# A hybrid decoder layer on eight cores: a sixth place in the weight ring, a changed unit order, attention steps three units apart

## The diff under test

- A place 10 of the ring, overlaying `zn`, `ga` and a little more, from the second unit (`kv1`) on until stream position `zn3`; a place 9, overlaying `gb` and `yo`, from `ga3` until stream position `gb3`. So six places up to `zn3`, five for some units, six again from `ga3`, eight in the middle of the gates and seven from `gb3` on (as many as before there).
- `BETWEEN` puts one more own unit behind `kv7`, `kv8` and `kv9`, two more behind `kv10`: `ga0` to `ga7` stand ahead of `kv11` (`kv11` is unit 57 in place of 52, counted from 0).
- Attention steps three units apart, and all side stages behind `kv11` at smaller `late(n)`. `late(28)` now is the same unit (`a4`) that `late(33)` was, so from `a2` on each stage stands at the unit at which it stood.
- `pooled_hi` and `pooled_lo` move to `gb7`, as place 9 overlays their output. Two exponentials of the sample row move behind the splits of their unit. The `kT` gathers are issued over nine units in place of twelve.

```diff
-R_LATE = 9
+R_LATE = 11
-BETWEEN = (0, 5, 4, 4, 4, 4, 4, 3, 3, 3, 2, 0)
+BETWEEN = (0, 5, 4, 4, 4, 4, 4, 4, 4, 4, 4, 0)
-def ring(order, slots, extra):
+def ring(order, slots, extra, leave=None):
-        free = [s for s, at in extra.items() if at == n] + free
+        free = [s for s, at in extra.items() if at == n] + [s for s in free if (leave or {}).get(s) != n]
-RAW = ring(STREAM, R, {5: AT[("kv", 11)] + 5, 6: AT[("kv", 11)] + 10, 7: AT[("gb", 15)] + 7, 8: AT[("a", 5)] + 9})
+PLACE_ZN, PLACE_GB = 10, 9
+RAW = ring(STREAM, R, {PLACE_ZN: AT[ORDER[1]], PLACE_GB: AT[("w1", 3)] + 6, 5: AT[("kv", 11)] + 5, 6: AT[("kv", 11)] + 10, 7: AT[("gb", 15)] + 7, 8: AT[("a", 5)] + 9},
+           {PLACE_ZN: AT[("zn", 3)], PLACE_GB: AT[("gb", 3)]})
...
+                elif slot == PLACE_GB:
+                    used(sp, ("w1", 3))
...
-                   pace=lambda g: late(3 * g // 4))
+                   pace=lambda g: late(g // 2 + g // 8))
# TensorE
-                (late(8), turn_blocks), (late(11), sample_blocks), (late(15), group_sums),
-                (late(17), lambda: sample_scores(0)), (late(18), sample_window), (late(21), lambda: sample_scores(1)),
-                (late(27), turn_sample), (late(29), lambda: sample_values(0)), (late(31), lambda: sample_values(1)),
-                (late(33), turn_sample_out))
-            for n, stage in ((7, turn_probs), (3, scores), (10, values)):
+                (late(5), turn_blocks), (late(8), sample_blocks), (late(12), group_sums),
+                (late(14), lambda: sample_scores(0)), (late(15), sample_window), (late(17), lambda: sample_scores(1)),
+                (late(23), turn_sample), (late(25), lambda: sample_values(0)), (late(26), lambda: sample_values(1)),
+                (late(28), turn_sample_out))
+            for n, stage in ((6, turn_probs), (3, scores), (8, values)):
                 for t in range(4):
-                    side.setdefault(late(n + 4 * t), []).append(lambda t=t, stage=stage: stage(t))
+                    side.setdefault(late(n + 3 * t), []).append(lambda t=t, stage=stage: stage(t))
# ScalarE
-                (late(0), pooled_hi, queries), (late(2), keep_values), (late(5), block_exp), (late(13), sample_block_exp),
-                (after(("ga", 15), TURN + 1), sigmoid_ga), (late(21), sample_window_exp), (late(23), sample_exp),
+                (late(0), queries), (after(("gb", 3), 4), pooled_hi), (late(2), keep_values), (late(3), block_exp), (late(10), sample_block_exp),
+                (after(("ga", 15), TURN + 1), sigmoid_ga), 
-            behind = stages(*((late(4 + 4 * t), lambda t=t: exps(t)) for t in range(4)))
+            behind = stages(*((late(4 + 3 * t), lambda t=t: exps(t)) for t in range(4)))
+            behind.setdefault(late(17), []).append(sample_window_exp)
+            behind.setdefault(late(19), []).append(sample_exp)
-                for n, stage in ((7, keep_probs), (11, keep_out)):
+                for n, stage in ((6, keep_probs), (9, keep_out)):
# VectorE
-                (late(6), block_weights), (late(9), keep_blocks),
-                (late(12), sample_block_max), (late(14), sample_block_probs), (late(16), rank_blocks),
-                (late(18), choose_blocks), (late(19), lambda: sample_max(0)), (late(20), sample_window_max), (late(22), lambda: sample_max(1)),
-                (late(24), sample_probs), (late(27), keep_turned),
+                (late(4), block_weights), (late(6), keep_blocks),
+                (late(9), sample_block_max), (late(11), sample_block_probs), (late(13), rank_blocks),
+                (late(15), choose_blocks), (late(16), lambda: sample_max(0)), (late(17), sample_window_max), (late(18), lambda: sample_max(1)),
+                (late(21), sample_probs), (late(23), keep_turned),
             for n, stage in ((3, maxima), (5, weigh)):
                 for t in range(4):
-                    side.setdefault(late(n + 4 * t), []).append(lambda t=t, stage=stage: stage(t))
+                    side.setdefault(late(n + 3 * t), []).append(lambda t=t, stage=stage: stage(t))
```

More of the change, by code:

```diff
@@ L214, in build @@
                                               ("yo", [P, 8, 2, NR], F32R), ("pcT", [PBLK, 4, P], F32), ("mask", [P, SEQ], F32))
+        _, raw9 = overlay(("to_gb", [P, 4 * SEQ], F32), ("raw9", [P, XUNIT], F32))
+        _, raw9_r = overlay(("to_gb2", [P, 4 * SEQ], F32), ("raw9_r", [P, XUNIT], F32R))
         _, mask_r = overlay(("to_mask", [P, 4 * SEQ + 16 * NR + 16 * NR + 4 * P], F32), ("mask_r", [P, SEQ], F32R))
@@ L228, in build @@
         xo = sb("xo", [P, KD, 2, NX], F32R)
-        qT, zp, zn, ga = sb("qT", [P, NH, NR]), sb("zp", [P, 8, NR]), sb("zn", [P, 8, NR]), sb("ga", [P, 16, NR])
+        qT, zp = sb("qT", [P, NH, NR]), sb("zp", [P, 8, NR])
+        raw10, = overlay(("raw10", [P, XUNIT], F32))
+        raw10_r, = overlay(("raw10_r", [P, XUNIT], F32R))
+        zn, ga = sb("zn", [P, 8, NR]), sb("ga", [P, 16, NR])
+        pcs8, pcg8, mk, sc32 = sb("pcs8", [8, NBLK]), sb("pcg8", [8, NBLK]), sb("mk", [8, NSEL]), sb("sc32", [8, NSEL])
+        sb("rest10", [P, XUNIT - 24 * NR - 2 * NBLK - 2 * NSEL])
         uT, pa, pb_ = sb("uT", [P, 8, NX]), sb("pa", [P, 2, NX]), sb("pb_", [P, 2, NX])
@@ L242, in build @@
         cmask, cm01 = sb("cmask", [P, PBLK]), sb("cm01", [P, PBLK])
-        pcs8, pcg8, mk, sc32 = sb("pcs8", [8, NBLK]), sb("pcg8", [8, NBLK]), sb("mk", [8, NSEL]), sb("sc32", [8, NSEL])
         pcs, pns = sb("pcs", [NBLK, 8]), sb("pns", [1, 16])
@@ L347, in raw_of @@
             s = RAW[u][0]
-            return (raw[:, s, :] if s < R else (raw5, raw6, raw7, raw8)[s - R][:, :])[:, 0:size_of(u)]
+            return (raw[:, s, :] if s < R else (raw5, raw6, raw7, raw8, raw9, raw10)[s - R][:, :])[:, 0:size_of(u)]
         def low_of(u):
             s = RAW[u][0]
-            return (raw_r[:, s, :] if s < R else (raw5_r, raw6_r, raw7_r, raw8_r)[s - R][:, :])[:, 0:size_of(u)]
+            return (raw_r[:, s, :] if s < R else (raw5_r, raw6_r, raw7_r, raw8_r, raw9_r, raw10_r)[s - R][:, :])[:, 0:size_of(u)]
         def high_of(u):
@@ L860, in pooled_hi @@
                 act.wait_ge(y_done, 1)
+                used(act, ("gb", 3))
                 act.activation(yo[:, :, 0, :], zp[:, :, :], ACT.Copy).then_inc(yh_done, 1)
@@ L925, in _ @@
                 (after(("w1", 3), 1), lambda: sigmoid_hidden(1)), (after(("zn", 7), TURN + 1), sigmoid_z),
-                (late(0), pooled_hi, queries), (late(2), keep_values), (late(5), block_exp), (late(13), sample_block_exp),
-                (after(("ga", 15), TURN + 1), sigmoid_ga), (late(21), sample_window_exp), (late(23), sample_exp),
+                (late(0), queries), (after(("gb", 3), 4), pooled_hi), (late(2), keep_values), (late(3), block_exp), (late(10), sample_block_exp),
+                (after(("ga", 15), TURN + 1), sigmoid_ga),
                 (after(("gb", 15), TURN + 1), sigmoid_gb),
-                (late(34), gated_hi))
-            behind = stages(*((late(4 + 4 * t), lambda t=t: exps(t)) for t in range(4)))
+                (late(29), gated_hi))
+            behind = stages(*((late(4 + 3 * t), lambda t=t: exps(t)) for t in range(4)))
+            behind.setdefault(late(17), []).append(sample_window_exp)
+            behind.setdefault(late(19), []).append(sample_exp)
             for t in range(4):
-                for n, stage in ((7, keep_probs), (11, keep_out)):
-                    side.setdefault(late(n + 4 * t), []).append(lambda t=t, stage=stage: stage(t))
+                for n, stage in ((6, keep_probs), (9, keep_out)):
+                    side.setdefault(late(n + 3 * t), []).append(lambda t=t, stage=stage: stage(t))
                 side.setdefault(after(("b", 2 * t + 1), TURN + 1), []).append(lambda t=t: merged_hi(t))
@@ L1284, in _ @@
                 (after(("gn", 0), 4), dup_gates), (after(("gn", 0), 5), keep_gates), (("kv", 11), pooled),
-                (("kv", 10), sample_queries), (late(0), identity, pooled_lo), (late(1), keep_values), (late(2), block_max),
-                (late(6), block_weights), (late(9), keep_blocks),
-                (late(12), sample_block_max), (late(14), sample_block_probs), (late(16), rank_blocks),
-                (late(18), choose_blocks), (late(19), lambda: sample_max(0)), (late(20), sample_window_max), (late(22), lambda: sample_max(1)),
-                (late(24), sample_probs), (late(27), keep_turned),
-                (late(32), keep_sample_out), (late(33), gate_out), (late(35), gated_lo))
+                (("kv", 10), sample_queries), (late(0), identity), (after(("gb", 3), 4), pooled_lo), (late(1), keep_values), (late(2), block_max),
+                (late(4), block_weights), (late(6), keep_blocks),
+                (late(9), sample_block_max), (late(11), sample_block_probs), (late(13), rank_blocks),
+                (late(15), choose_blocks), (late(16), lambda: sample_max(0)), (late(17), sample_window_max), (late(18), lambda: sample_max(1)),
```

(4 more changed lines are left out.)

## The computation

```
h = x @ w_in + b_in          # columns: pool input u | pool gate zp | q | k,v of 3 branches | gn | zn | gates ga, gb
A = (pool_mix(u) * silu(zp)) @ w_up_pool
B = (nsa(q, kv, cache, sigmoid(gn)) * silu(zn)) @ w_up_nsa     # compressed, selected and window attention
y = layer_norm(ALPHA * x + (sigmoid(ga) * A + sigmoid(gb) * B) @ w_out)
```

## The kernel as it stood

| | |
|---|---|
| time, three runs | median 537.17 us (535.86 to 537.65) |
| profiled execution | 536.02 us, largest span 534.5 us (core 5) |
| spans of the cores 0 to 7 | 523.4, 534.3, 528.6, 516.8, 522.8, 534.5, 517.0, 528.3 us |
| TensorE busy | 507.1 us (95%) |
| VectorE, ScalarE, GpSimd busy | 334.1, 264.8, 128.8 us |
| DMA | 138.31 MB, mean 259 GB/s |

### Its profile

One profiled execution on the slowest core, in us unless ns is written; L12 is line 12 of the kernel. 1 busy time (PEld: TensorE's weight loads), 2 busy tenths in 40 slices (PEclk: granted clock), 3 DMA queues, 4 the chain that ended last, 5 costly groups with the idle time before them and its releaser, 6 DMA issues.

```text
span 534.5 us, 8134 instructions; the slowest of 8 cores (516.8 to 534.5 us)
## 1 busy us (share of the span) xinstructions
PE 507.1 (95%) x3078; PEld 375.3 (70%) x3078; DVE 334.1 (63%) x356; ACT 264.8 (50%) x231; POOL 128.8 (24%) x116
## 2 busy tenths in 40 slices
PE   4999999999999999989999979999999999899992
PEld 3897779888879698878789646664656456456582
DVE  1567543354555544474535778679688748598895
ACT  2465431362543631352342767486447557486660
POOL 0203843011332431111000454414664001000000
PEclk9899998999999999989999999999999999989997
DMA  7997959694968778994965899986779959999931
GB/s 141 312 322 236 320 200 283 210 306 164 286 229 292 238 231 168 287 275 170 225 228 179 257 324 339 332 321 250 248 248 318 355 213 279 328 329 348 374 143 42
DMA packets 24207, 138.31 MB, mean 259 GB/s; under 512 B 4110, under 2 KB 4254, under 8 KB 9890
## 3 DMA queue, kind: packets, MB, share of 16 engines
q1 hardware_dynamic: 19032, 124.09, 71.6%
q0 software_dynamic: 5136, 13.69, 9.2%
HBM read 136.56 MB, written 2.31 MB: 260 GB/s over the span
## 4 chain that ended last, share of the span: by engine, by line
PE 80%; DMA 12%; SPq 2%; ACT 2%; DVE 2%; issue 1%; DVEq 1%; ACTq 0%
PE bank L538 14%; PE bank L539 13%; PE bank L540 13%; DMA raw<-units 9%; PE bank L523 8%; PE bank L524 8%; PE bank L525 8%; DMA raw<-x_all 3%; PE bank L578 3%; SPq L391 2%; PE bank L681 1%; PE bank L707 1%; PE bank L742 1%; PE bank L563 1%; PE bank L654 1%
## 5 line engine op out<-in xcount | busy, mean ns | idle before, releaser
L962 DVE TENSOR_TENSOR raw_r<-raw,hi 128x2048 fp32r<-128x2048 f32 (+2 forms) x116 | 247.9, 2146 | 118.4 <-ACT hi L810 117.7
L810 ACT ACTIVATE hi<-raw 128x2048 fp32r<-128x2048 f32 (+2 forms) x116 | 207.8, 1798 | 141.1 <-DMA raw<-units 111.1
L523 PE MATMUL bank<-xall,hi 128*128 128x256 f32 (+1 forms) x384 | 111.6, 291 | 7.2 <-DVE raw_r L962 6.8
L524 PE MATMUL bank<-xall,hi 128*128 128x256 f32 (+1 forms) x384 | 109.7, 286 | 0.0
L525 PE MATMUL bank<-xall,raw_r 128*128 128x256 f32 (+1 forms) x384 | 109.7, 286 | 0.0
L538 PE MATMUL bank<-hi,xo 128*66 128x512 f32 (+2 forms) x272 | 105.5, 389 | 0.0
L539 PE MATMUL bank<-hi,xo 128*66 128x512 f32 (+2 forms) x272 | 104.2, 385 | 0.0
L540 PE MATMUL bank<-raw_r,xo 128*66 128x512 f32 (+2 forms) x272 | 104.1, 385 | 0.0
L523 PEld LDWEIGHTS bank<-xall,hi 128*128 128x128 f32 x384 | 74.2, 193 | 9.5 <-issue 8.9
L524 PEld LDWEIGHTS bank<-xall,hi 128*128 128x128 f32 x384 | 74.3, 194 | 0.4
L525 PEld LDWEIGHTS bank<-xall,raw_r 128*128 128x128 f32 x384 | 73.9, 192 | 0.0
(11 more groups left out here) (259 smaller groups left out, 575.0 us busy)
## 6 DMA issues: line engine op xcount, KB each, us to landing
raw<-units SPq DMA_DIRECT2D x110, 1024.0 KB, 9.4
raw<-x_all SPq DMA_DIRECT2D x8, 514.0 KB, 13.2
raw<-units SPq DMA_DIRECT2D x8, 256.0 KB, 14.8
raw<-units SPq DMA_DIRECT2D x2, 512.0 KB, 13.2
raw<-x_own SPq DMA_DIRECT2D x1, 640.0 KB, 13.5
gain_b<-ln POOLq DMA_DIRECT2D x1, 528.0 KB, 9.1
shift_b<-ln POOLq DMA_DIRECT2D x1, 528.0 KB, 13.6
xnat<-x_nat POOLq DMA_DIRECT2D x1, 528.0 KB, 18.8
```

The costliest lines, as they stand in the source:

```text
L523: pe.matmul(out, wh, xall[:, 0, k, cols], start=(k == 0), stop=False)
L524: pe.matmul(out, wh, xall[:, 1, k, cols], start=False, stop=False)
L810: act.activation(h, r, ACT.Copy).then_inc(hi_done, 1)
L962: dve.tensor_tensor(lo, r, h.bitcast(F32), ALU.subtract).then_inc(lo_done, 1)
```

## Expected

Core 5, the slowest, was taken to lose some 14 of its 17.5 us against core 6 to TensorE waits and half clock; -0.7 - 3.7 + 0.1 + 0.7 = -3.6 us, from 537.17 to 533.6, range 528.5 to 539.5.

## On the chip

Change in run time: -0.44%.

The changed kernel takes 532.73 us (median of 22 runs, 531.64 at the lowest), beside 535.90 us for the kernel before in as many runs. The ratio is 0.9956, with a 95% interval of 0.9936 to 0.9976: 2.4 us are gained, at least 1.3 and at most 3.4. (The two medians lie 3.2 us apart; the means of the same runs, without one of 584.73 us, 2.5.) The forecast was 533.6, reckoned from 537.17, the median of the three runs shown. By its time it was met within 0.9 us, but its gain, 3.6 us or 0.67%, is more than the interval allows: a part of the agreement comes from the base, which was 1.3 us too high. The execution profiled after took 531.96 us (536.0 before).

What follows compares the result with a forecast made beforehand.

Steps and rivals of the forecast that it cites:

- W1: TensorE's 0.74 us wait ahead of `kv2`, for VectorE's split: would go, -0.7 us (bounds -0.74 and 0).
- W3: 3.28 us wait at 315 to 318, turning `ga4`-`ga7`: becomes 3.4 behind `kv11`, slow clock stays, +0.1 (-5.0 to +1).
- W2: 2.10 us wait at 228 to 230, turning `zn0`-`zn3`: goes with 1.58 us of slow clock, -3.7 us.
- rival A: Earlier loads behind `kv11` make W3 go too, with its slow clock: 528.6 us, chance 0.20.
- Further steps: Attention steps after the first and the sample row: margins mostly hold, `sample_probs` nearer `turn_sample`, +0.7 us for all.
- W4: 3.02 us wait at 466 to 469, turning `b2`-`b3` at `b5`, half clock behind: unchanged, 0.
- B: Nothing gained: W2 moves to `kv9` or `zn7`, or 3.1 us behind `kv11` comes as two waits; 537.5 us, chance 0.20.
- C: Slower: attention steps don't fit into three units, TensorE waits 1.3 us twice, half clock behind three waits; 541.3 us, chance 0.18.

Runs made afterwards that it cites:

- third set: Slowest of cores 0 to 3: kernel before 533.1 us, change 529.9, without place 10 532.9, old unit order 534.9, kernel before with place and late norm loads 524.5.

## Review

### Why the prediction was right, and where it wasn't

On core 5 the prediction can be followed step by step. Its change of -4.3 us stands against a sum of -3.6, but that is in part luck: W1 missed by 0.8 us one way and W3 by 0.7 us the other, and they paid for each other. Where the prediction went wrong is in taking core 5's sum as the gain of the metric, which was 2.4 us and not 3.6.

**W1 (-0.7): missed.** `kv2` still waits, 0.53 us, and a wait of 0.28 us came at 46.5. The load was issued earlier, as said, but did not land earlier against TensorE. The chains of waits of core 5, before and then after:

```profile
48.46 7.43 DMA raw<-units
```

```profile
43.67 10.84 DMA raw<-units
```

Issued 4.8 us sooner, it took 3.4 us longer and landed 1.4 us sooner, and TensorE was ready for `kv2` 1.2 us sooner too. It is what the prediction said of W3, that an earlier issue only waits longer in a full queue, and did not ask of W1. Term: 0.1 in place of -0.7.

**W2 (-3.7): right, place and size on core 5.** ScalarE's timeline of the changed kernel, core 5, behind `kv8`:

```profile
219.07 1.92 ACT L820 ACTIVATE hi<-raw 128x2048 fp32r<-128x2048 f32 x1 [10.68 <-DMA raw<-units]
...
222.37 1.91 ACT L820 ACTIVATE hi<-raw 128x2048 fp32r<-128x2048 f32 x1 [1.03 <-DMA raw<-units]
```

and two units of the compression's first layer in TensorE's:

```profile
222.56 4.62 PE L588 MATMUL bank<-ct,raw 128*128 128x164 f32 x32
...
232.56 4.62 PE L588 MATMUL bank<-ct,raw 128*128 128x164 f32 x32
```

ScalarE still stands for `zn5`'s load, but starts its split at 219.07, not at 227.50, and the second unit runs at full clock like the first, where the earlier trace rows had 4.62 and 6.20. The margin was worked out too wide, though. The load is issued some 17 us ahead of the end of `kv8`, as said, but lands less than 1 us ahead of it on core 5 and 1.3 us behind it on core 4. There the chain of waits has the load, then VectorE's timeline:

```profile
199.28 18.92 DMA raw<-units
```

```profile
220.36 2.29 DVE L975 TENSOR_TENSOR raw_r<-raw,hi 128x2048 fp32r<-128x2048 f32 x1 [10.90 <-ACT hi L820]
...
223.48 0.32 DVE L1046 TENSOR_TENSOR pa<-uT 128x156 f32<-128x156 f32 x1
...
225.65 2.29 DVE L975 TENSOR_TENSOR raw_r<-raw,hi 128x2048 fp32r<-128x2048 f32 x1
```

The prediction reckoned with 9.5 us under way, the time of a load issued at 217.90; at 199.28 it took 18.92. The sixth place is not the reason, or not alone. Three loads of the kernel before were issued in the same stretch, at 200.9 to 206.4 us, and took 15.1 to 17.5 (core 5: from issue to landing, then the busy time by engine with granted clock, DMA share, GB/s):

```profile
DMA to landing us min/median/max: 15.1/16.7/17.5
206.00:218.00 12.00, 12.00 (x101) 11.96 (x100) 0.89 (x5) 1.90 (x1) 0.49 (x1) 1.00 0.95 184
```

The DMA engines are 95% busy there and move 184 GB/s. Copies of the window buffers, which GpSimd issued at 201 to 207 us, fall into it; whether they are the cause wasn't tried. On core 4 VectorE does a step of the pool sums (L1046 to L1060) between the splits of `zn5` and `zn6`, and TensorE waits 1.00 us for the second. In a second trace of the changed kernel, that of the third set, cores 4 and 6 wait there, 1.00 and 0.80 us. `kv9`, priced at 0 to 0.8 us, waits 0.37 us on one core of that trace and on none of the first.

Undoing the place brings waits of over 1 us back on seven cores of one trace and six of the other; adding it alone takes them away on all. What the experiments don't bear out is that it all hangs on `zn5` leaving `kv8`'s place: with the place alone it keeps that place and W2 goes, and without the place, in the changed order, it has left it and TensorE waits for other loads. What the place does in each comparison is that loads just ahead of and behind `kv8` are issued earlier and so are done earlier.

**W3 (+0.1): the mechanism right, the term a little high.** ScalarE behind the last key tile, core 5, after, against the earlier trace rows:

```profile
309.22 1.91 ACT L820 ACTIVATE hi<-raw 128x2048 fp32r<-128x2048 f32 x1 [2.14 <-DMA raw<-units]
...
314.36 1.91 ACT L820 ACTIVATE hi<-raw 128x2048 fp32r<-128x2048 f32 x1 [1.77 <-DMA raw<-units]
316.29 1.28 ACT L888 ACT_TABLE_LOAD   x1
317.59 0.26 ACT L888 ACTIVATE pcm<-pcm 128x64 f32<-128x64 f32 x1
318.46 1.91 ACT L820 ACTIVATE hi<-raw 128x2048 fp32r<-128x2048 f32 x1 [0.62 <-DMA raw<-units]
...
323.24 1.91 ACT L820 ACTIVATE hi<-raw 128x2048 fp32r<-128x2048 f32 x1 [2.38 <-DMA raw<-units]
325.06 0.67 ACT L895 ACTIVATE prob<-bank,stat 128x512 f32<-128x512 f32 x1
```

```profile
305.25 17.85 DMA raw<-units
```

The splits start 4.1 to 5.1 us apart, each ended by a load. The load that `exps(0)` stands behind was issued at 305.25 and took 17.85 us, where the one of the earlier trace rows took 12.14: issued earlier, it waits longer. That was the argument against rival A. The split of the wait was judged less well: `turn_blocks` has 2.50 us and `turn_probs(0)` 0.18. Together they are 2.7 us on core 5 (3.3 on cores 0 and 7, 3.1 on core 2), for 3.4 forecast; on cores 1, 3, 4 and 6 it is only 0.5 to 1.2. A spell of slow clock follows on cores 0, 2 and 5, as forecast, and not on core 7; here core 5 (busy time by engine, then granted clock):

```profile
325.40:328.60 3.20, 3.20 (x9) 1.71 (x8) 3.05 (x5) 2.40 (x5) 0.00 (x0) 0.50 1.00 323
```

Term: 2.7 + 1.7 = 4.4 for 5.0 before, -0.6.

**Further steps (+0.7): about the size, another place.** No step waits at `turn_probs(1)` to `(3)`. Step 2 of core 5 by TensorE's timeline (last scores, turning of the probabilities) and VectorE's (end of `weigh`):

```profile
346.04 0.79 PE L665 MATMUL bank<-mask_r,ident_r 128*128 128x512 f32 x1
...
357.91 1.09 PE L679 MATMUL bank<-cst,prob 128*128 128x128 f32 x8
```

```profile
356.34 0.88 DVE L1145 TENSOR_SCALAR prob<-prob,stat 128x512 f32<-128x512 f32 x2
```

From 346.83 to 357.22 are 10.4 us, for 9.8 forecast, and 0.7 us are left before TensorE asks. ScalarE's rows in it show what the table load takes:

```profile
352.86 1.28 ACT L895 ACT_TABLE_LOAD   x1
354.15 0.69 ACT L895 ACTIVATE prob<-bank,stat 128x512 f32<-128x512 f32 x1
```

The exponential starts 0.01 us behind the load. In the Trainium skill, "ScalarE: Activation LUTs", section "What ACT_TABLE_LOAD costs", a drain of 1.38 us comes on top; the trace doesn't agree, and with it step 2 would have used up the 0.7 us and waited. What was paid instead is 0.33 us at `kv8`, which nothing in the prediction named: in the new order VectorE does the first pool sums ahead of that split. With the place alone, in the old order, no core waits there. And there is `turn_sample` on cores 1 and 3, which the prediction did name: 0.58 us on core 1, with half clock behind it. Its timeline and the window behind:

```profile
398.27 1.12 PE L732 MATMUL bank<-cst,S_all 8*128 8x8 f32 x16 [0.58 <-DVE S_all L1221]
```

```profile
399.90:403.30 3.40, 3.40 (x9) 1.86 (x8) 3.40 (x6) 0.00 (x0) 0.00 (x0) 0.50 1.00 330
```

Those are not the slowest cores (518.3 us for core 1), so the end doesn't see it in this execution. In the second trace it stands on cores 5 and 7 (0.57 and 0.56 us), the two slowest there, on core 7 with half clock behind it. Term on core 5 of the first: 0.3 for 0.7.

**W4 (0): right in size, in other parts.** 2.87 us for 3.02. This time no slow clock follows (1.7 us before), and 1.7 us stand at the last units, none before: 4.6 for 4.7. The late norm loads, which remove both, show that the wait and those at the end are one shortage of weight loads. That no half clock came here is chance, as cores 2 and 7 have it behind 2.32 and 2.61 us at the same chunk. "The norm loads hang on `a4` as before" was the right row to look at, but the prediction took it as fixed: moving them was worth 0.8% more.

Sum of the terms as measured: 0.1 - 3.7 - 0.6 + 0.3 - 0.1 = -4.0, with 4.3 in the spans. The metric gained less, 2.4 us. It is the slowest of eight cores: of the four cores at 528 to 531 us after (0, 2, 5, 7) it is enough that one meets W3, W4 and their slow clock in full. Core 5's sum, with the full 3.7 us of W2, was taken as the gain of the metric; that is the mis-sized step. 1.58 us of that term were slow clock, and in the kernel before W2 stood on five cores (1.91 to 2.24 us, and 0.93 on a sixth) while half clock followed on two of them, 1 and 5, the two slowest. A core that happens to escape it has only the wait to lose. How much each of these contributes in runs without a trace stays open, so this account of the missing 1.2 us is argued, not shown.

Of the rivals, A (both waits go) is refuted by the 2.50 us at `turn_blocks`, and the row of 17.85 us says why. B (whose sum gives 537.7 and not 537.5) priced `kv9`, but the 1.00 us at `zn6` on core 4 is of its kind. C is refuted for this order by step 2, with only 0.7 us to spare. A fourth case wasn't thought of: that place 10 carries all of the gain, and the rest of the change none.

### What to carry to other kernels

Price a change of several parts part by part against the waits in the timeline, and run the parts alone: here one ring place did all of it (0.9933 alone, 0.9956 with the rest), and the rest without it nothing (532.9 against 533.1 us). Where loads already come one behind another at full DMA share, part or all of an earlier issue turns into a longer flight: `kv2`'s load was issued 4.8 us sooner and took 3.4 us more, the fourth one behind `kv11` some 5 us sooner against `kv11`'s end and took 5.7 more; `zn5`'s, issued some 17 us sooner against `kv8`'s end, landed some 10 sooner. So take a flight time from a load that was issued in the same stretch, and look for traffic to take out of it, as with the two broadcast loads. And a gain read off one core need not be that of the slowest of eight.

### What the runs showed of the hardware

- Two broadcast loads of one row of the norm's parameters into 66 partitions (528 KB each by the profile's table of DMA issues) slow the weight loads beside them by more than their bytes. In the three stretches of 5 us from 441 to 456 us on core 5 the DMA engines moved 259, 249 and 259 GB/s with them and 277, 380 and 324 without, at a DMA share of 0.98 to 1.03. That is 1.1 MB less in 15 us (an estimate from these six numbers), though up to 1.06 MB of what was moved are the broadcasts themselves. The load of the rows of x, of the same 528 KB and issued beside them, took 18.7 us to land with them and 10.2 without, so the three slow one another too, and what one of them costs alone isn't known.
- Whether half clock follows a wait of 2 to 4 us could not be told from the wait. At one place in the kernel before (W2) waits of 2.01 and 2.10 us had it behind them on cores 1 and 5, waits of 1.91, 2.15 and 2.24 us on cores 4, 2 and 0 had not. In the two traces of the changed kernel it followed four of eight waits of 2.7 to 3.8 us in all behind `kv11`, and at the chunk of `b` those of 2.32 and 2.61 us (cores 2 and 7) but not that of 2.87 us (core 5). TensorE's timeline of core 7, then the busy time by engine behind it and behind that of core 5:

```profile
464.60 0.56 PE L573 MATMUL bank<-cst,nat 66*128 66x66 f32 x3 [2.61 <-ACT nat L845]
```

```profile
464.50:467.90 3.40, 3.30 (x11) 2.11 (x12) 3.40 (x3) 3.12 (x3) 0.00 (x0) 0.50 1.03 333
```

```profile
463.40:466.80 3.40, 3.40 (x17) 1.99 (x15) 3.40 (x3) 3.10 (x2) 0.00 (x0) 1.00 0.98 308
```

- Half clock also comes behind a short wait or none: for 3.4 us behind 0.58 us at `turn_sample` (16 matmuls of 8x8), and on seven of eight cores of the kernel before (five after) for 3.4 us, beginning at 79 to 86 us, without a wait ahead, behind the narrow matmuls of `gn0` (24 columns). Whether the narrow matmuls are the cause wasn't tried.
- A table load of ScalarE costs the 1.28 us of its own row and no more here: the next instruction starts 0.01 to 0.02 us behind it (316.29 and 352.86 us on core 5).
